# Four input slabs of a float32 decoder trunk: activations made stationary, and the product turned by transposes

### What is the reference?

```python
def hybrid_mixer(h, w_in, w_out, ...):
    (qa, ka, va, qh, fh, ih, gh, qkm, vm, om, im, fm) = split_cols(h @ w_in, IN_SIZES)
    ...                                   # windowed attention on qa, ka, va
    f_gate = lb + (1.0 - lb) * jax.nn.sigmoid(fz)          # fz = fh
    log_f = jnp.log(jnp.maximum(f_gate, TINY))
    k_h = (1.0 - lb) * jax.nn.sigmoid(-fz)
    o_h = hgrn2_chunkwise(jax.nn.silu(qh).reshape(hs), k_h.reshape(hs), ih.reshape(hs), log_f.reshape(hs))
    ...
    qk = jax.nn.silu(causal_depthwise_conv(qkm, conv_w))
    ...                                   # mLSTM on qk, vm, om, im, fm
    return jnp.concatenate([y_attn, y_hgrn, y_mlstm], axis=-1) @ w_out

for l in range(DEPTH):
    x = x + hybrid_mixer(rms_norm(x, norm_mix[l]), w_in[l], w_out[l], ...)
    x = x + peer_ffn(rms_norm(x, norm_ffn[l]), ...)
```

### What was edited?

The four slabs that are wanted with channels on partitions are multiplied like the others, activations stationary. ScalarE then copies the finished product out of PSUM (`keep_natural`), TensorE turns it back into the same banks by eight 128x128 transposes (`turn_back`), put after the first piece of the next slab for fh and qh, behind `turn_k` for qkm0 and after `attend(1)` for qkm1, and ScalarE's drain waits for those transposes. The drain of a turned slab also has one more piece rounded ahead of it.

```diff
+TURNED_BACK = [j for j, (name, _, _) in enumerate(SLABS) if name in ("fh", "qh", "qkm0", "qkm1")]
...
+        natural = region(15360, 1024).rearrange("p (b n) -> p b n", b=NB)
...
             def project(l, p):
...
-                    if name in ("fh", "qh", "qkm0", "qkm1"):
-                        d = dst.rearrange("p b (m t) -> p (b m) t", m=2)
-                        for m in range(4):
-
-                            mm = products(d[:, m, :], [x[:, i, m * P:(m + 1) * P] for x in w], [x[:, c, :] for x in h],
-                                          first and m % 2 == 0, last and m % 2 == 1)
-                    else:
-                        for b in range(NB):
-                            mm = products(dst[:, b, 0:n], [x[:, c, b * P:(b + 1) * P] for x in h], [x[:, i, :] for x in w], first, last)
+                    for b in range(NB):
+                        mm = products(dst[:, b, 0:n], [x[:, c, b * P:(b + 1) * P] for x in h], [x[:, i, :] for x in w], first, last)
...
+                def turn_back(j):
+
+                    pe.wait_ge(natural_kept.sem, natural_kept.upto(l, TURNED_BACK.index(j) + 1))
+                    d = pair(j).rearrange("p b (m t) -> p (b m) t", m=2)
+                    for m in range(4):
+                        for b in range(NB):
+                            mm = pe.transpose(d[:, m, b * P:(b + 1) * P], natural[:, b, m * P:(m + 1) * P], ident)
+                    mm.then_inc(turned_back.sem, 1)
...
+                steps[4], steps[8] = lambda: turn_back(0), lambda: turn_back(1)
...
+                def turn_k_back():
+                    turn_k()
+                    turn_back(5)
+
+                def attend_back():
+                    attend(1)
+                    turn_back(6)
...
-                steps[23], steps[24] = turn_q, turn_k
+                steps[23], steps[24] = turn_q, turn_k_back
...
+                steps[29] = attend_back
...
-                def drain(j):
+                def keep_natural(j):
 
                     round_to(4 * j + 6)
                     act.wait_ge(pieces_used.sem, pieces_used.upto(l, 4 * (j + 1)))
+                    act.activation(natural, pair(j), ACT.Copy).then_inc(natural_kept.sem, 1)
+
+                def drain(j):
+
+                    round_to(4 * j + (7 if j in TURNED_BACK else 6))
+                    if j in TURNED_BACK:
+                        act.wait_ge(turned_back.sem, turned_back.upto(l, TURNED_BACK.index(j) + 1))
+                    else:
+                        act.wait_ge(pieces_used.sem, pieces_used.upto(l, 4 * (j + 1)))
...
+                keep_natural(0)
                 drain(0)
...
+                keep_natural(1)
                 drain(1)
...
                 drain(4)
+                keep_natural(5)
                 round_to(27)
...
                 batch_exps(1)
+                keep_natural(6)
                 batch_exps(2)
                 drain(6)
```

More of the change, by code:

```diff
@@ L352, in trunk @@
         drained = signal("drained", NS)
+        natural_kept = signal("natural_kept", len(TURNED_BACK))
+        turned_back = signal("turned_back", len(TURNED_BACK))
         ln_args = signal("ln_args", 1)
@@ L603, in project @@
                 j, q = p // 4, p % 4
-                name, _, n = SLABS[j] if j < NS else ("w_out", 0, 512)
+                n = SLABS[j][2] if j < NS else 512
                 pe.wait_ge(lo_ready.sem, lo_ready.upto(l, p + 1))
```

### What does the profiler show before the change?

One profiled execution on the slowest core, in us unless ns is written; L12 is line 12 of the kernel. 1 busy time (PEld: TensorE's weight loads), 2 busy tenths in 40 slices (PEclk: granted clock), 3 DMA queues, 4 the chain that ended last, 5 costly groups with the idle time before them and its releaser, 6 DMA issues.

```text
span 3394.8 us, 30474 instructions
## 1 busy us (share of the span) xinstructions
PE 2438.5 (72%) x10079; PEld 1663.2 (49%) x10079; DVE 2666.5 (79%) x3609; ACT 857.5 (25%) x1604; POOL 1195.9 (35%) x1028
## 2 busy tenths in 40 slices
PE   7999987612540099999989999967026401999998
PEld 7888876501330064444489787855013300544443
DVE  5776599998999985656667865999988999856666
ACT  5455400004880020000044544000058700200000
POOL 0000043334433335767600000333344333366774
PEclk9999998756775599999999999988567655999999
DMA  5545699999999979999945465999999999799998
GB/s 188 165 152 180 202 375 399 399 368 360 418 406 363 391 238 410 409 399 409 399 138 172 139 203 184 405 401 402 365 361 419 403 369 360 269 407 406 409 409 340
DMA packets 279678, 1119.50 MB, mean 330 GB/s; under 512 B 28696, under 2 KB 41184, under 8 KB 212960
## 3 DMA queue, kind: packets, MB, share of 16 engines
q0 software_dynamic: 147456, 805.37, 59.8%
q1 hardware_dynamic: 132064, 312.17, 25.5%
HBM read 1115.35 MB, written 2.10 MB: 329 GB/s over the span
## 4 chain that ended last, share of the span: by engine, by line
PE 50%; DVE 35%; DMA 8%; DVEq 3%; issue 3%; ACT 1%; POOL 1%; SPq 0%; POOLq 0%; ACTq 0%
DVE work L2093 26%; PE PS L974 25%; PE PS L598 18%; DMA work<-in_peer_u_dram,idx 5%; DVEq L1979 2%; PE PS L967 2%; PE PS L957 2%; DMA late<-in_peer_v_dram 1%; DVE gain L1980 1%; DVE gain L1981 1%; DVE gain L2042 1%; DVE gain L2045 1%; DMA raw<-in_w_in_dram 1%; DVE work L2050 1%; DVE gain L1983 1%
## 5 line engine op out<-in xcount | busy, mean ns | idle before, releaser
L2093 DVE CUSTOM_DVE_ANT_0 work<-work,PS 128x2048 f32<-128x2048 f32 x496 | 1110.9, 2284 | 45.1 <-DMA work<-in_peer_u_dram,idx 28.1
L1453 POOL DMA_INDIRECT work<-in_peer_u_dram,idx x512 | 505.2, 987 | 1765.4 <-DVEq L2057 868.8
L1467 POOL DMA_INDIRECT late<-in_peer_v_dram,idx x344 | 466.5, 1356 | 260.5 <-DVEq L2160 116.8
L2159 DVE SCALAR_TENSOR_TENSOR xs<-late,pre,xs 128x1024 f32<-128x1024 f32 x296 | 380.5, 1285 | 218.1 <-DMA late<-in_peer_v_dram,idx 217.0
L944 PE MATMUL PS<-cst,pre 128*128 128x128 f32 x4 | 1.9, 474 | 575.2 <-DVEq L2140 575.2
L944 PEld LDWEIGHTS PS<-cst,pre 128*128 128x128 f32 x4 | 0.7, 182 | 576.4 <-DVEq L2140 576.4
L598 PE MATMUL PS<-hi,hT_hi 128*128 128x512 f32 (+1 forms) x704 | 274.5, 390 | 2.4 <-DVE lo L1564 2.4
L1467 POOL DMA_INDIRECT hn<-in_peer_v_dram,idx x168 | 224.0, 1333 | 145.4 <-DVEq L2160 56.0
L598 PE MATMUL PS<-hi,hT_lo 128*128 128x512 f32 (+1 forms) x704 | 268.4, 381 | 0.0
L598 PE MATMUL PS<-lo,hT_hi 128*128 128x512 f32 (+1 forms) x704 | 268.1, 381 | 0.0
L2159 DVE SCALAR_TENSOR_TENSOR xs<-hn,pre,xs 128x1024 f32<-128x1024 f32 x136 | 174.7, 1285 | 111.4 <-DMA hn<-in_peer_v_dram,idx 110.9
(11 more groups left out here) (335 smaller groups left out, 4360.0 us busy)
## 6 DMA issues: line engine op xcount, KB each, us to landing
late<-in_peer_v_dram SPq DMA_DIRECT2D x144, 512.0 KB, 6.7
hn<-in_peer_v_dram SPq DMA_DIRECT2D x128, 512.0 KB, 6.7
raw<-in_w_in_dram SPq DMA_DIRECT2D x40, 1024.0 KB, 5.0
gain<-in_w_in_dram SPq DMA_DIRECT2D x38, 1024.0 KB, 4.9
raw<-in_w_out_dram SPq DMA_DIRECT2D x16, 1024.0 KB, 5.2
gain<-in_w_out_dram SPq DMA_DIRECT2D x16, 1024.0 KB, 5.2
work<-in_peer_query_dram SPq DMA_DIRECT2D x16, 512.0 KB, 7.1
query_raw<-in_peer_query_dram SPq DMA_DIRECT2D x8, 1024.0 KB, 10.8
```

The costliest lines, as they stand in the source:

```text
L1453: pool.indirect_dma_start(out=urow[r % URING], out_offset=None, in_=experts, in_offset=bass.IndirectOffsetOnAxis(ap=idx[:, b, k:k + 1], ax ...
L1467: pool.indirect_dma_start(out=vrow[r % VRING], out_offset=None, in_=halves_v, in_offset=bass.IndirectOffsetOnAxis(ap=idx[:, b, k:k + 1], a ...
L2093: dve.tensor_tensor_reduce(u, u, h, 1.0, 0.0, ALU.mult, ALU.add, pre[:, b, r % PICKS:r % PICKS + 1]).then_inc(u_free.sem, 1)
L2159: dve.scalar_tensor_tensor(out=x, in0=vrow[r % VRING], scalar=pre[:, b, k:k + 1], in1=x, op0=ALU.mult, op1=ALU.add)
```

### How long did it take before?

| | |
|---|---|
| median time | 3393.92 us |
| span of the profiled execution | 3394.8 us |
| PE busy | 2438.5 us (72%) |
| VectorE busy | 2666.5 us (79%) |
| ScalarE busy | 857.5 us (25%) |
| chain that ended last | PE 50%, DVE 35%, DMA 8% |
| of that, projection products (L598) | 18% |

### What was predicted before the run?

TensorE was taken to pace the input projection, with the path from fh and qh to the mixer deciding. Two layers of 11 us delay less 0.5 us saving add 21 us: 3415 us, range 3402 to 3428.

### Did it help?

The edit cost 0.72% of the run time.

The changed kernel takes 3418.02 us (median; 3416.16 to 3419.74), the kernel before 3393.9 us: the ratio is 1.0072, with a 95% interval of 1.006 to 1.0084. The change costs 24 us. The profiled execution's span goes from 3394.8 to 3417.9 us.

The account below looks back on a forecast made before the run.

Parts of the forecast that it names:

- the lateness of two drains: Input projection: fh drain about 6 us later, qh drain another 5 us, 11 us per layer; slower by over 0.2% 0.86.
- the rounding of one more piece: ScalarE, in order, rounds one more piece behind its load before these drains; qh drain falls behind rounding seen at 78.27 us.
- TensorE runs dry: Input projection: VectorE's splits wait behind the late drains, so TensorE lacks `lo`; later PE-bound slabs give nothing back.
- the net saving on TensorE: Input projection: wide products save about 0.35 us on 32 pieces, 11 us; transposes add 7 us; net some 4 us.
- half a microsecond per layer for qkm0 and qkm1: Slabs qkm0 and qkm1 have slack, so their net saving of half a microsecond per layer is kept.

### Why was the prediction right, and which term of it missed?

The forecast was 3415 us within 3402 to 3428, slower; measured were 3418.0 us against 3393.9 us.

**The main cause is the lateness of two drains, as forecast.** A drain is ScalarE's step that takes a finished slab of products out of PSUM; a split is VectorE's step that makes the remainder `lo` of a weight piece, without which TensorE cannot start that piece. The slabs fh and qh feed the gate arithmetic and the level work of one of the mixers, and VectorE, in its program order, holds the splits of the next weight pieces behind that work. With the change the fh drain starts at 55.99 us instead of 51.12 us and the qh drain at 85.13 us instead of 74.15 us, and qa0, which follows them and the small slab kv, begins 11.2 us later in the first layer and, counted from that layer's first product, 11.0 us later in the second. In the kernel before, with only these two drains made late (each waits for one more piece of products and rounds one more piece first) and no copy, transpose or wide product added, the time was 3417.3 us: the whole loss. With everything the change added, but the transposes right behind their own slab and no rounding ahead of the drain, the time was 3403.1 us.

The traces of all six kernels show the link: qa0 begins 16.4 to 16.9 us after the qh drain in the first layer, whatever products, copies and transposes the kernel runs (us):

| kernel | qh drain starts | qa0 begins | between |
|---|---|---|---|
| before | 74.15 | 90.78 | 16.63 |
| changed | 85.13 | 102.00 | 16.87 |
| before, two drains late | 85.45 | 101.89 | 16.44 |
| before, wide products alone | 72.82 | 89.38 | 16.56 |
| changed, no extra rounding | 81.41 | 98.20 | 16.79 |
| changed, transposes at once, no extra rounding | 75.94 | 92.56 | 16.62 |

In the second layer it is 16.5 to 17.7 us. Between the two stand, before and after the change, work of ScalarE and VectorE on what was drained, a split, the load that it releases (5.04 and 5.27 us in the first layer), the rounding of what was loaded and its split.

**The delays.** The forecast was about 6 us for the fh drain and, with 5 us more, 11 us for the qh drain. Measured: 4.87 us and 10.98 us, so the added part is 6.11 us; that the qh drain was met so closely is in part luck, as the two parts were off by about a microsecond in opposite directions. The forecast named the rounding of one more piece, which the change puts ahead of these drains, as what the qh drain waits behind. The profile shows it: the copy of qh is done at about 78.9 us, the eight transposes start at 80.94 us and take 1.03 us, but ScalarE first waits 3.81 us for the load of a kv piece, rounds it at 82.74 us and loads a table at 83.84 us. That load is late because the split that releases it hangs on the late fh drain. With that one rounding taken out of the changed kernel and all else kept, the qh drain started at 81.41 us. The Trainium skill, "TensorE: Matmul & The Clock Gate", in the table at its head, calls ScalarE's and VectorE's queues strict FIFO; the trace agrees, for the drain stood behind that rounding some 3 us after its transposes were done. The larger part is the place of the transposes, behind a whole further piece: with the rounding already out, moving them to the end of their own slab took the time from 3415.7 to 3403.1 us.

**TensorE runs dry, and little gives it back.** Its waits for `lo` in the first layer's projection rose from 1.3 to 9.1 us. In the later slabs the wide products run at an unchanged pace (168 in 38.10 us on both sides). Of the 11.2 us by which qa0 is late in the first layer, 10.46 us are left at the first product of the second.

**The term that missed: the net saving on TensorE.** The forecast put a piece of 24 wide products 0.35 us below one of 48 narrow ones, 11 us in all, less 7 us for transposes, 4 us net. The transposes cost about what was forecast (0.87 to 1.02 us for eight). The saving is smaller: in the first layer the 96 wide products after the first piece took 21.99 us, 0.2291 us each, 5.50 us a piece against 5.79 us, so 0.29 us; and in slab qh it is mostly lost. With the wide products alone put into the kernel before, without copies and transposes, the fh drain started 1.06 us earlier and the qh drain only 1.33 us: ScalarE, held up by a late load and a rounding, was still loading a table when TensorE had finished the slab. The whole kernel's time was then 3392.5 us against 3393.4 us, no difference that can be measured. The changed kernel, which has the products' saving, is no faster than the one with late drains only (3418.0 and 3417.3 us); as the qh drain sets qa0 in both, this compares the trade on qkm0 and qkm1 alone, and there no gain is seen.

The forecast's sum has a slip here too. It keeps half a microsecond per layer for qkm0 and qkm1, but its own figures give that per slab (4 x 0.35 - 0.88 = 0.52 us), 1.04 us per layer; with it the sum would be 3414 us. The runs cannot show a term of this size: from qa0's start to the first keys' scores, which follow the projections, the first layer takes 430.6 - 102.0 = 328.6 us, before 417.9 - 90.78 = 327.1 us, but in the kernel with late drains alone, whose products there are those of before, 427.4 - 101.89 = 325.5 us. Two stretches of about 4 us at a granted clock of 0.57 and 0.60 lie in it after the change, one at 0.58 before. The place of those scores after:

```profile
L907 PE MATMUL PS<-keysT,gain x16: 275/276/377, 430.6 to 2139.0; 128*128 128x128 f32 x16
```

**The pace of the products.** The Trainium skill, "TensorE: Matmul & The Clock Gate", section "Wait — 56ns, not 53.3ns?", gives N / 2.4 GHz + about 2.5 ns from one start to the next, for back-to-back matmuls of N columns at the higher clock. As an estimate from this figure of the Trainium skill, 48 products of 256 columns would take 5.24 us and 24 of 512 columns 5.18 us, a saving of 0.06 us a piece. The trace differs: 0.1206 us and 0.2268 us from start to start at a granted clock of 1.00, each above that figure by more than 10 ns, and the measurement decides.

**What stays open.** With the transposes at the end of their own slabs, 9.6 us of loss remain by the medians, 6.8 us by the spans of the profiled executions. In those, the first layer's projections cost nothing (first keys' scores at 418.0 us for 417.9 us); in the second layer qa0 begins 4.1 us later after that layer's first product, and 3.1 us of these are there when the qh drain starts (1768.60 - 1716.87 = 51.73 us for 1764.73 - 1716.11 = 48.62 us). Two pauses of 1.1 us for the copies lie in that stretch; the rest was not traced to a cause. Nor did timing settle how much the extra rounding alone is worth: undoing it moved qa0 forward by 3.8 us in the first layer and 2.2 us in the second, and the median by 2.3 us, with overlapping runs.

### What carries over to other kernels?

Before trading a faster matmul form for a later result, look at who holds work behind that result: here two drains that came 5 and 11 us later in each layer cost 24 us, since the splits and loads of the next weights stood behind them in other engines' program order. A step added on an in-order engine should not be put in front of the work that others wait for: the transposes stood behind a whole further piece of products, and one extra piece of "rounding ahead" stood in front of the second drain and waited for a load that the lateness of the first drain had delayed. To price such a change, delay the result alone in the old kernel: that one edit gave the whole loss.

### What did the runs show of the hardware that was not expected?

In the changed kernel's first layer a pause of about 2 us was followed by a stretch at half clock. TensorE waited 2.03 us before 70.50 us, and the wide products, 0.23 us apart before, soon came 0.43 us apart:

```profile
70.50 0.50 PE L602 MATMUL PS<-hi,hT_hi 128*128 128x512 f32 x1 [2.03 <-DVE lo L1593]
...
71.57 0.63 PE L602 MATMUL PS<-hi,hT_hi 128*128 128x512 f32 x1
72.00 0.63 PE L602 MATMUL PS<-lo,hT_hi 128*128 128x512 f32 x1
```

A pause of that length does not decide it. At the same place in the second layer of the same execution TensorE waited longer, 2.37 us, and the products stayed 0.23 us apart:

```profile
1771.75 0.50 PE L602 MATMUL PS<-hi,hT_hi 128*128 128x512 f32 x1 [2.37 <-DVE lo L1593]
1772.08 0.39 PE L602 MATMUL PS<-lo,hT_hi 128*128 128x512 f32 x1
1772.31 0.40 PE L602 MATMUL PS<-hi,hT_lo 128*128 128x512 f32 x1
```

Busy time by stretch in the changed kernel's first layer (PE, PEld, DVE, ACT, POOL, then the granted clock, DMA share and GB/s):

```profile
62.00:70.50 8.50, 5.74 (x25) 4.43 (x25) 4.42 (x5) 4.78 (x4) 0.00 (x0) 1.00 0.25 64
70.50:77.97 7.47, 7.36 (x24) 5.62 (x25) 6.94 (x13) 1.16 (x2) 0.00 (x0) 0.77 0.29 72
...
87.50:92.28 4.78, 4.78 (x25) 4.78 (x25) 3.67 (x5) 1.94 (x2) 0.00 (x0) 0.59 0.46 113
```

The granted clock was 1.00 up to the end of the pause and 0.77 in the 7.47 us after it, a mix of the two levels 2.4 and 1.2 GHz; after the longest wait, 5.52 us, it was 0.59, and a kv piece took 4.78 us instead of 2.97 us. Before the change the stage from 62 to 96 us ran at 1.00. The slower pieces cost little by themselves, since the chain of waits ran through VectorE, the loads and ScalarE at the time. In the kernel with only the two drains late the same piece ran at 1.00 (71.90 to 78.00 us), and qa0 began as late, at 101.89 us.
